# Stick-breaking attention: running sums added onto the scores in PSUM, scores of two heads on alternating row halves, projections dealt over the heads

## The edit

The running sums are accumulated onto the bank that holds the scores, with a triangular matrix that includes the diagonal, and ScalarE's exponential reads that bank; VectorE's min, subtraction and addition fall away. The scores are written for two heads at a time, with wider right sides, in turn from partitions 0 to 63 and 64 to 127. The V projection is split by token tile and placed between the heads, as are six chunks of the output projection for tile 0. Four banks hold scores, four buffers hold the attention weights, and the mask of the weights becomes an affine_select. In the last RMSNorm turn of the layer the banks are others.

```diff
+        Z_BANKS, V_BANKS = 4, (4, 5)
+        PAIRS = ((0, 2), (1, 3), (4,), (5,), (6,), (7,))
+        V_AT = {1: (1, 0), 3: (1, 1), 5: (2, 0), 6: (2, 1), 7: (3, 0), 9: (3, 1)}
+        ROWS_AT = {11: 0, 12: 1, 13: 2, 14: 3, 15: 4, 16: 5}
+        EVAC_AT = (1, 5, 8, 11)
+        PAIRS_AT = {11: (0, 1), 13: (2,), 15: (3,), 17: (4,)}
...
# GpSimd
-                pool.tensor_tensor(diag(att[:, i % 2]), diag(att[:, i % 2]), mask2, ALU.mult).then_inc(att_ready, 1)
+                pool.affine_select(out=diag(att_of(i)), in_=diag(att_of(i)), pattern=[[0, 2], [1, P]], compare_op=ALU.is_ge,
+                                   fill=0.0, base=-1, channel_multiplier=-1).then_inc(att_ready, 1)
...
# ScalarE
             def log_part(i):
+                z = ps[:, i % Z_BANKS, 0:NZ]
                 act.wait_ge(z_done, i + 1)
                 if i >= 2:
-                    act.wait_ge(w_ready, i - 1)
+                    act.wait_ge(sp_ready, i - 1)
...
             def att_part(i):
-                act.wait_ge(la_ready, i + 1)
-                if i >= 2:
-                    act.wait_ge(oh_done, i - 1)
-                act.activation(att[:, i % 2], w_log[:, i % 2], ACT.Exp).then_inc(att_exp, 1)
+                act.wait_ge(after_done, i + 1)
+                if i >= 4:
+                    act.wait_ge(oh_done, i - 3)
+                act.activation(att_of(i), ps[:, i % Z_BANKS, 0:NZ], ACT.Exp).then_inc(att_exp, 1)
...
             for i in range(SB_H + 2):
                 if i < SB_H:
                     log_part(i)
                 if i >= 2:
                     att_part(i - 2)
-                if 1 <= i <= N_QKV - N_QK:
-                    evac_v(i - 1)
-                if i >= 5 and i % 2 == 1:
-                    head_hi((i - 5) // 2)
-            head_hi(SB_H // 2 - 1)
+                if i in EVAC_AT:
+                    evac_v(EVAC_AT.index(i))
+                for k in PAIRS_AT.get(i, ()):
+                    heads_hi(k)
+                if i in EVAC_AT:
+                    split_hi(A_QKV + N_QK + EVAC_AT.index(i) + SPLITS)
+            heads_hi(len(PAIRS) - 1)
...
# TensorE
-            def scores(i):
-                rows = slice((i % 2) * SB_D, (i % 2 + 1) * SB_D)
-                if i >= 2:
-                    pe.wait_ge(w_ready, i - 1)
-                for b, (s, t) in enumerate(((0, 0), (1, 1), (0, 1))):
-                    last = mm(ps[:, i % 2, b * P:(b + 1) * P], kT[rows, i // 2, s * P:(s + 1) * P],
-                              qT[rows, i // 2, t * P:(t + 1) * P], start=True, stop=True)
-                last.then_inc(z_done, 1)
+            def scores(pr):
+                if pr >= 2:
+                    pe.wait_ge(att_exp, 2 * pr - 2)
+                for s, c0, n in ((0, 0, 2 * P), (1, 2 * P, P)):
+                    for i in (2 * pr, 2 * pr + 1):
+                        rows = slice((i % 2) * SB_D, (i % 2 + 1) * SB_D)
+                        last = mm(ps[:, i % Z_BANKS, c0:c0 + n], kT[rows, pr, s * P:(s + 1) * P], qT[rows, pr, s * P:SEQ],
+                                  start=(s == 0), stop=True, skip_group_check=True)
+                        if s == 1:
+                            last.then_inc(z_done, 1)
...
-                o = ps[:, 3 + i % 3]
-                mm(o[:, 0:2 * P], neg_after[:, :], sp_m[:, i % 2, 0:2 * P], start=True, stop=True)
-                mm(o[:, 2 * P:NZ], neg_after[:, :], sp_m[:, i % 2, 2 * P:NZ], start=True, stop=False)
-                mm(o[:, 2 * P:NZ], neg_ones[:, :], sp_m[:, i % 2, P:2 * P], start=False, stop=True).then_inc(after_done, 1)
+                o, sp_i = ps[:, i % Z_BANKS], sp_m[:, i % 2]
+                mm(o[:, 0:NZ], neg_from[:, :], sp_i[:, 0:NZ], start=False, stop=True, skip_group_check=True)
+                mm(o[:, P:2 * P], neg_ones[:, :], sp_i[:, 2 * P:NZ], start=False, stop=True, skip_group_check=True).then_inc(after_done, 1)
...
             scores(0)
-            scores(1)
+            project_v(0, 0)
+            project_v(0, 1)
             for i in range(SB_H + 2):
-                if i < N_QKV - N_QK:
-                    if i:
-                        pe.wait_ge(act_evac, 12 + N_QK + i)
-                    project_N(A_QKV + N_QK + i, 2)
-                if i + 2 < SB_H:
-                    scores(i + 2)
+                if i % 2 == 0 and i + 2 < SB_H:
+                    scores(i // 2 + 1)
                 if i < SB_H:
-                    sums_after(i)
...
+                    sums(i)
+                if i == SB_H + 1:
+                    pe.wait_ge(att_exp, SB_H - 2)
+                    rows_of(0, 1)
+                    rows_of(1, 1)
                 if i >= 2:
                     head_o(i - 2)
-            for c in (2, 3, 4, 5):
-                pe.wait_ge(oh_ready, c + 1)
-                out_rows(A_WO, ATT_OUT_BANKS, c)
-            pe.wait_ge(oh_ready, SB_H // 2)
-            out_rows(A_WO, ATT_OUT_BANKS, 6, 7)
+                if i in V_AT:
+                    project_v(*V_AT[i])
+                if i in ROWS_AT:
+                    if ROWS_AT[i] == 0:
+                        pe.wait_ge(act_evac, 12 + N_QK + N_QKV - N_QK)
+                    rows_of(ROWS_AT[i], 0)
+            for c in (2, 3, 4, 5):
+                rows_of(c, 1)
+            for c in (6, 7):
+                for t in range(TILES):
+                    rows_of(c, t)
...
# VectorE, per head
-                stt(sp_m[:, i % 2], ps[:, i % 2, 0:NZ], 0.0, lg[:, i % 2], ALU.max, ALU.add).then_inc(sp_ready, 1)
-                stt(w_log[:, i % 2], ps[:, i % 2, 0:NZ], 0.0, lg[:, i % 2], ALU.min, ALU.subtract).then_inc(w_ready, 1)
-            def log_att(i):
-                vec.wait_ge(after_done, i + 1)
-                vec.wait_ge(w_ready, i + 1)
-                tt(w_log[:, i % 2], w_log[:, i % 2], ps[:, 3 + i % 3, 0:NZ], ALU.add).then_inc(la_ready, 1)
+                stt(sp_m[:, i % 2], ps[:, i % Z_BANKS, 0:NZ], 0.0, lg[:, i % 2], ALU.max, ALU.add).then_inc(sp_ready, 1)
```

More of the change, by code:

```diff
@@ L79, in trunk @@
     SCAT_BANKS = (6, 7, 2, 6)
-    OUT_BANKS, ATT_OUT_BANKS = (0, 1, 4, 5), (2, 3, 4, 5)
+    OUT_BANKS, ATT_OUT_BANKS = (0, 1, 4, 5), (4, 5, 0, 1)
+    Z_BANKS, V_BANKS = 4, (4, 5)
     def slot_of(i):
@@ L271, in trunk @@
         before = sb("before", [P, P])
-        after_at = nc.sbuf_base
-        neg_after = sb("neg_after", [P, P])
+        from_at = nc.sbuf_base
+        neg_from = sb("neg_from", [P, P])
         level_at = nc.sbuf_base
@@ L348, in trunk, with pairs_of, pair_bank, att_of @@
         lg = level[:, 0:6, :].rearrange("p a b -> p (a b)").rearrange("p (a n) -> p a n", a=2)
-        w_log = gain[:, 0, 0:2 * NZ].rearrange("p (a n) -> p a n", a=2)
+        att_more = gain[:, 0, 0:2 * NZ].rearrange("p (a n) -> p a n", a=2)
+        PAIRS = ((0, 2), (1, 3), (4,), (5,), (6,), (7,))
+        GROUP = {pr: k for k, prs in enumerate(PAIRS) for pr in prs}
+        def pairs_of(t, k):
+            prs = PAIRS[k]
+            return t[:, prs[0]:prs[-1] + 1:2, :]
+        def pair_bank(k):
+            n = len(PAIRS[k])
+            return ps[:, 6 + PAIRS[k][0] % 2, 0:n * SEQ].rearrange("p (a n) -> p a n", a=n)
+        def att_of(i):
+            return att[:, i % 4] if i % 4 < 2 else att_more[:, i % 4 - 2]
         v_att = xn
@@ L365, in over @@
             return put, at
-        put, end = over(after_at)
+        put, end = over(from_at)
         nat = put("nat", [P, 8, NE])
@@ L394, in trunk @@
         y_small = over(ones_at)[0]("y_small", [P, 512])
-        assert end[0] <= after_at and ones_at + 4 * 512 <= after_at
+        assert end[0] <= from_at and ones_at + 4 * 512 <= from_at
         back_last = over(sel_at)[0]("back_last", [SLOTS, TILES, P])
@@ L453, in trunk @@
             sem(n) for n in ("silu_done", "act_ready", "hT_done", "hTh_ready", "hTl_ready"))
[L454 to L457, removed]
+        z_done, log_ready, sp_ready, spm_ready = (
+            sem(n) for n in ("z_done", "log_ready", "sp_ready", "spm_ready"))
+        after_done, att_exp, att_ready, oh_done, oh_ready = (
+            sem(n) for n in ("after_done", "att_exp", "att_ready", "oh_done", "oh_ready"))
         baT_ready, lgT_ready, counts_read = sem("baT_ready"), sem("lgT_ready"), sem("counts_read")
@@ L472, in trunk @@
         ACT1, TURN1 = ACT0 + PARTS * PHASES, TURN0 + PARTS * PHASES
+        V_AT = {1: (1, 0), 3: (1, 1), 5: (2, 0), 6: (2, 1), 7: (3, 0), 9: (3, 1)}
+        ROWS_AT = {11: 0, 12: 1, 13: 2, 14: 3, 15: 4, 16: 5}
+        EVAC_AT = (1, 5, 8, 11)
+        PAIRS_AT = {11: (0, 1), 13: (2,), 15: (3,), 17: (4,)}
+        XT_BANKS = ((0, 1, 2, 3),) * 3 + ((2, 3, 6, 7),)
         def stepped(eng, st):
@@ L666, in _ @@
             keep(before[:, :], [[1, P]], -1, -1)
-            after(pool.memset(neg_after[:, :], -1.0))
-            keep(neg_after[:, :], [[-1, P]], -1, 1)
+            after(pool.memset(neg_from[:, :], -1.0))
+            keep(neg_from[:, :], [[-1, P]], 0, 1)
             after(pool.memset(tri_blk[:, :], 1.0))
@@ L706, in diag @@
```

(138 more changed lines are left out.)

## The computation

```python
q, k, v = split(xn @ w_qkv, 3)
for qb in range(2):                      # two blocks of 128 queries
    kn = (qb + 1) * 128
    z = einsum('bhtd,bhsd->bhts', q[block qb], k[:kn]) * 64 ** -0.5
    mask = s_pos < t_pos
    log_keep = where(mask, log_sigmoid(-z), 0)
    after = cumsum(log_keep, axis=3, reverse=True) - log_keep
    att = where(mask, exp(log_sigmoid(z) + after), 0)
    out = att @ v[:kn]
o = concat(out) @ w_out
```

## Where the time went without the edit

| | us |
|---|---|
| median of 3 runs | 1257.47 (1257.18 to 1259.06) |
| the profiled execution, its own time | 1259.5 |
| span of its profile | 1257.5 |
| TensorE busy | 1187.2 (94%) |
| VectorE busy | 687.1 (55%) |
| ScalarE busy | 560.1 (45%) |
| GpSimd busy | 51.8 (4%) |
| first scores of the stage start at | 439.5 |
| output projection of the stage ends at | 529.5 |

### Profiler output for the unedited kernel

How to read it: one execution, slowest core, us unless ns; L and a number is a source line. 1 busy time by engine, 2 the same in 40 slices (tenths; PEclk the granted TensorE clock), 3 DMA queues, 4 the chain that set the end, 5 groups by cost and what they waited for, 6 DMA issues and landing times.

```text
span 1257.5 us, 15929 instructions
## 1 busy us (share of the span) xinstructions
PE 1187.2 (94%) x6375; PEld 886.5 (70%) x6375; DVE 687.1 (55%) x754; ACT 560.1 (45%) x635; POOL 51.8 (4%) x90
## 2 busy tenths in 40 slices
PE   5999889999998999889998999999999989999996
PEld 5989868888877998677844848638658458476351
DVE  4875665444545346378814857408668048484053
ACT  4761344433334458357704636307447047264041
POOL 7000000000000015000000000000000000000000
PEclk9999999999998999989999999999999999999999
DMA  9622049655553441238889999999999899998992
GB/s 311 180 101 68 34 134 375 222 191 182 186 171 131 160 151 47 86 125 323 323 326 422 419 420 421 371 421 421 418 382 419 332 421 419 404 417 320 421 417 106
DMA packets 116927, 352.08 MB, mean 280 GB/s; under 512 B 8096, under 2 KB 55216, under 8 KB 116848
## 3 DMA queue, kind: packets, MB, share of 16 engines
q1 hardware_dynamic: 115552, 347.11, 72.0%
q0 software_dynamic: 1296, 3.90, 1.0%
HBM read 349.93 MB, written 1.05 MB: 279 GB/s over the span
## 4 chain that ended last, share of the span: by engine, by line
PE 84%; DMA 6%; DVE 5%; ACT 2%; POOL 2%; issue 1%; SPq 0%; POOLq 0%; DVEq 0%; ACTq 0%
PE ps L525 19%; PE ps L526 19%; PE ps L527 19%; PE ps L1541 7%; PE ps L1562 6%; DMA arena_c<-in_o_moe_w_dram 5%; PE ps L1486 2%; PE ps L1523 2%; DVE all_lo L1712 1%; PE ps L1498 1%; PE ps L1413 1%; PE ps L1265 1%; POOL level L643 1%; PE ps L1423 1%; PE ps L1260 1%
## 5 line engine op out<-in xcount | busy, mean ns | idle before, releaser
L1712 DVE TENSOR_TENSOR all_lo<-arena_c,all_hi 128x1408 fp32r<-128x1408 f32 (+1 forms) x120 | 170.8, 1448 | 220.0 <-ACT all_hi L771 219.6
L771 ACT ACTIVATE all_hi<-arena_c 128x1408 fp32r<-128x1408 f32 (+1 forms) x120 | 146.5, 1247 | 247.2 <-DMA arena_c<-in_o_moe_w_dram 195.7
L1712 DVE TENSOR_TENSOR all_lo<-arena_a,all_hi 128x1408 fp32r<-128x1408 f32 (+1 forms) x96 | 138.3, 1471 | 23.9 <-ACT all_hi L771 23.5
L525 PE MATMUL ps<-all_hi,xg_hi 128*128 128x512 f32 (+1 forms) x384 | 145.2, 378 | 2.9 <-ACT u_act L1012 2.9
L526 PE MATMUL ps<-all_lo,xg_hi 128*128 128x512 f32 (+1 forms) x384 | 144.4, 376 | 0.0
L527 PE MATMUL ps<-all_hi,xg_lo 128*128 128x512 f32 (+1 forms) x384 | 143.7, 374 | 0.0
L771 ACT ACTIVATE all_hi<-arena_a 128x1408 fp32r<-128x1408 f32 (+1 forms) x96 | 119.3, 1263 | 54.8 <-PE ps L527 35.4
L525 PE MATMUL ps<-all_hi,x_hi 128*128 128x512 f32 (+1 forms) x336 | 125.5, 373 | 4.2 <-DVE all_lo L1705 2.3
L526 PE MATMUL ps<-all_lo,x_hi 128*128 128x512 f32 (+1 forms) x336 | 122.9, 366 | 0.0
L527 PE MATMUL ps<-all_hi,x_lo 128*128 128x512 f32 (+1 forms) x336 | 122.7, 365 | 0.0
L1705 DVE TENSOR_TENSOR all_lo<-arena_a,all_hi 128x2048 fp32r<-128x2048 f32 x40 | 91.5, 2292 | 47.2 <-ACT all_hi L764 47.2
(11 more groups left out here) (350 smaller groups left out, 1869.0 us busy)
## 6 DMA issues: line engine op xcount, KB each, us to landing
arena_c<-in_o_moe_w_dram SPq DMA_DIRECT2D x136, 704.0 KB, 9.3
arena_a<-in_o_moe_w_dram SPq DMA_DIRECT2D x120, 704.0 KB, 9.0
arena_c<-in_o_moe_w_dram SPq DMA_DIRECT2D x45, 1024.0 KB, 14.1
arena_a<-in_o_moe_w_dram SPq DMA_DIRECT2D x35, 1024.0 KB, 15.6
arena_c<-in_e_ffn_w_dram SPq DMA_DIRECT2D x36, 512.0 KB, 4.8
arena_a<-in_e_ffn_w_dram SPq DMA_DIRECT2D x30, 512.0 KB, 4.9
arena_a<-in_e_w_in_dram SPq DMA_DIRECT2D x24, 512.0 KB, 8.8
arena_a<-in_o_w_qkv_dram SPq DMA_DIRECT2D x12, 512.0 KB, 4.2
```

What stands on the lines that cost most here:

```text
L525: pe.matmul(o, a_hi, b_hi, start=first, stop=False)
L771: act.activation(unit(all_hi, st), in_ring(WHERE[v][0] + off, st.size), ACT.Copy).then_inc(hi_done, 1)
L1712: tt(unit(all_lo, st), in_ring(WHERE[v][0] + off, st.size), unit(all_hi, st).bitcast(F32), ALU.subtract).then_inc(lo_done, 1)
```

## A guess before measuring

The prediction took TensorE to bound the attention stage. Its terms, -7 -1 +2 +2.5 +0.4, were summed to about -3 to -4 us, giving 1253.8 us with a range of 1247.5 to 1259.

## On the chip

New time over old: 0.9953, so close to no change.

| | before | after |
|---|---|---|
| median of 5 runs, us | 1258.57 (1257.18 to 1259.06) | 1252.06 (1251.05 to 1254.81) |
| span of the profile, us | 1257.5 | 1253.0 |
| first scores to the end of the last output product, us | 90.00 | 85.44 |
| from the end of the last output product to the first product of the router, us | 6.38 | 7.02 |
| from there to the first product of the expert stage, us | 14.17 | 14.43 |

The ratio of the times is 0.9953, with a 95% interval of 0.994 to 0.9966: 0.47% or 5.9 us faster (4.3 to 7.6). Of that, 3.6 us stand between the first scores and the first expert product of the two traces.

A forecast was written before the change was run, and what follows sets the result against it.

The forecast's parts named there:

- TensorE bounds the stage: Attention stage: TensorE busy for all of 10 us at full clock, while ScalarE has 8.23 us and VectorE 6.55 us.
- So the relief of VectorE is worth nothing: Attention stage: removing VectorE's min and addition is worth nothing by itself.
- A pair costs what one head did, -7 us: Scores: if the row halves run side by side, a pair costs 0.86 us in place of 1.72; 8 pairs save 7 us.
- Without overlap the wider right sides save 2 us: Scores: if the passes of the row halves do not run side by side, wider right sides save perhaps 2 us.
- Dealing costs 2 us of switches, and the saved weight loads give back 1 us: Between heads, about twelve operand switches cost 2 us; fewer weight loads in sums and V products save 1 us over 16 heads.
- A wait of 2 to 3 us behind head 11: At head 11, evictions and a weight half precede the next head's logarithms on ScalarE; TensorE waits 2 to 3 us.
- 0.4 us behind the stage, since tile 0 is summed later: Behind the attention stage: tile 0 is summed one chunk later, which costs some 0.4 us.
- The expert stage starts and ends earlier by the same: Expert stage: starts and ends earlier by the total saved, about 3 to 4 us, since its weights are loaded ahead.

## Afterwards

### Why the prediction came out as it did

The forecast was 1253.8 us, 3.7 us below the 1257.47 us known then; measured were 1252.06 us, 5.9 us less by the ratio (4.3 to 7.6). The main cause is that TensorE works on the scores of two heads at once, one on each row half: eight passes of a pair take 0.85 us, where one head's six passes took 0.86 before. Over the stage the scores took 13.4 us of TensorE's time before and 7.0 us after. With the two heads set apart by other products, a head's four passes alone took 0.85 us, the stage grew by 5.5 us (90.92 against 85.44) and the kernel took 1260.49 us (2.7 us of that come from a slower clock further on, see below). Shown by experiment as well: 2.6 us of the stage hang on the dealt projections, and 1.9 us come from a jump at the end of the program.

The trace of the kernel before already showed such an overlap. At the start of its stage the scores of heads 0 and 1 stood next to each other:

```profile
439.49 1.26 PE ps L1413 x12
```

Twelve passes took 1.26 us there, where two heads apart took 1.72, and some passes start 4 to 6 ns apart, where no two of one head start closer than 110 ns.

Added up over the records of TensorE's products, the stage's -4.56 us are -6.36 from the scores, -1.26 from the sums and the products with V, +1.65 from the projections, which now stand in more pieces, and +1.41 from waits (1.98 us idle in place of 0.57). Point by point:

- *TensorE bounds the stage* held: with only the sums moved onto the scores, VectorE had 15.3 us less to do and the stage took 89.87 us against 90.00.
- *So the relief of VectorE is worth nothing* failed. That kernel still ran in 0.998 of the time (0.9971 to 0.999). VectorE's program is shorter, and when it jumps over an unused loop at the end, 0.53 us pass in place of 2.13; ScalarE, which waits for it, starts 1.9 us earlier. With 50 idle one-element memsets put back into the changed kernel the wait was 2.08 us again. The Trainium skill, Runtime: NRT & Kernel Launch, section Instruction fetch mechanics, says that a taken branch to code that is not yet loaded waits for its load; the 2.13 and 0.53 us agree with that, and so do the packets of the instruction queues, which move in the long wait and not in the short one.
- *A pair costs what one head did, -7 us* held: 0.85 us a pair. The saving was 6.4 us and not 7, since heads 0 and 1 already overlapped in part before. The Trainium skill, TensorE: Matmul & The Clock Gate, section The mechanism, says that products on different row groups overlap, with starts some 4 ns apart, and that they start in program order. The trace agrees on the overlap (starts 7 ns apart). On the order it differs: with the passes written head after head, the second head's still started 14 ns behind the first's, and the pair took 0.86 us. The measurement decides: both heads must be next to each other in the program, in which order doesn't matter.
- *Without overlap the wider right sides save 2 us* failed: four wide passes cost 0.85 us, six narrow ones 0.86.
- *Dealing costs 2 us of switches, and the saved weight loads give back 1 us* held in size (+1.65 and -1.26). But dealing is a gain: with V and the output rows back in front and behind, it took 2.6 us more to the first expert product, since TensorE waited 4.0 us for ScalarE in place of 1.9 and worked at a lower clock around and behind the longest wait (0.75 and 0.82 in two stretches of 4 us). Overlap and dealing need each other. Stage in us, from single traces (the 89.87 is with six narrow passes for a head, the others with four wide ones):

| | projections in front and behind | dealt over the heads |
|---|---|---|
| one head's scores at a time | 89.87 | 90.92 |
| two row halves at once | 88.08 | 85.44 |

  Overlap is worth 1.8 us where ScalarE then becomes the limit, and 5.5 us where TensorE has something to fill with.
- *A wait of 2 to 3 us behind head 11* was 1.1 us, and another 0.8 us came where the first weight half stands in ScalarE's queue, in front of heads 4 and 5: 1.9 in all. The 0.6 us of waits of the kernel before fell away, which the forecast left out.
- *0.4 us behind the stage, since tile 0 is summed later*: 0.64 us to the router, and 0.26 more to the experts. With the old order of the last chunks 0.39 us came back. The other 0.25 us go with TensorE's clock, 0.50 during the transposes where it was 1.00 before, that is 1.2 in place of 2.4 GHz: with the old order and the slow clock it took 6.63 us to the router in two kernels, with the old order and the full clock 6.38. What set the clock there stays open, since the same idle time of 2.6 us stood in front of it in all three.
- *The expert stage starts and ends earlier by the same* held for its start (-3.64 us). The end gained the 1.9 us of the jump on top; -3.64 and -1.9 make -5.5, inside the interval. The forecast had the sign and the main mechanism and missed this term. That its 3.7 us meet the 3.64 so closely is in part luck: its terms add up to 3.1, the scores saved 0.6 us less, the waits cost 1.1 us less and the stretch behind the stage 0.5 us more.

Three kernels ran slower than the stretches up to the experts and the jump tell: with the heads apart 1260.49 us, with the projections back in front and behind 1256.67, and with the old order of the last chunks 1255.17. Their traces show where. In all eight kernels the first 30 us of the expert stage agree within 0.02 us. Then TensorE waits 2.9 us for ScalarE in each of them, and behind this wait its clock stays at 1.00 in five and falls to 0.50 in these three. Ten microseconds from 30 us on, before and with the heads apart:

```profile
580.04:590.04 10.00, 7.12 (x35) 5.78 (x34) 7.29 (x8) 6.03 (x7) 0.00 (x0) 1.00 0.95 344
580.66:590.66 10.00, 7.12 (x21) 5.60 (x21) 5.93 (x7) 4.64 (x6) 0.00 (x0) 0.66 0.93 332
```

By the products that follow, this cost 2.7 us with the heads apart, 2.7 with the old order and 1.3 with the projections back. In the kernel before and in the changed one it did not happen. So the kernel with the heads apart should be slower than before by 1.8 us up to the experts, less 1.9 from the jump, plus these 2.7, or 2.6 us; measured are 1.9 (0.8 to 3.1). Why the clock falls behind the same wait in some kernels and not in others stays open.

### What to carry to other kernels

Products with 64 rows on the two halves of the partitions are worth placing next to each other in TensorE's program: here eight passes took 0.85 us side by side, and 0.85 us for each four when other products stood between them. The two heads wrote different banks; the same bank was not tried. What this frees is only won if TensorE has other products to do while a slower engine works, so put the independent products between the dependent ones. And read the end of the chain for waits after a jump: here a shorter program of one engine moved 1.9 us there that have nothing to do with the change. Compare TensorE's clock in later stages too before a difference of 2 to 3 us is put down to an edit.

### What the runs showed of the hardware

- Passes started out of the written order: with both heads written one after the other, passes of the second ran beside the first's from the start, 14 ns behind.
- Behind VectorE's jump over the unused loop, 2.08 and 2.13 us passed in the two kernels with 841 recorded VectorE instructions, and 0.53 us in the six with 791 or 793. Whether the length decides or the place where the jump falls was not told apart.
- A granted clock of 0.50 followed 2.6 us of idle TensorE in two kernels, and 1.00 the same idle time in another. Behind a wait of 2.9 us in the expert stage it fell to 0.50 in three kernels and stayed at 1.00 in five, which cost 1.3 to 2.7 us.
